# Query sides 4 to 7 of the first block kept in idle mixer buffers for all three tiles

## The chip, the cores and the metric

The kernel is one program on one core of a Trainium2 chip (the other cores are idle). The metric is the device time of one execution, in microseconds (us). The engines of the core are called PE (TensorE), DVE (VectorE), ACT (ScalarE), POOL (GpSimd) and SP (SyncE, which here only starts transfers); sixteen DMA engines move the data.

## What is computed

One layer of a decoder trunk for 1024 prompt tokens and 64 sample tokens, all in float32, with 1024 columns:

```
x <- LN1(alpha*x + Mixer(x))        # RG-LRU, short convolution and memory attention, three RMS norms, one output projection
x <- LN2(alpha*x + PEER(x))

def block(xb):                      # PEER: xb is one tile of 128 tokens
    qb = einsum('td,de->te', xb, wq).reshape(128, 8, 2, 128)       # 16 "sides": 8 heads x 2
    sk = einsum('thpd,hpkd->thpk', qb, keys)                       # scores against 128 keys
    v1, i1 = top_k(sk[:, :, 0], 16);  v2, i2 = top_k(sk[:, :, 1], 16)
    top_s, ci = top_k(v1[..., :, None] + v2[..., None, :], 16)     # 16 of 256 pairs
    e = i1[ci // 16] * 128 + i2[ci % 16]                           # 16 of 16384 experts per head
    act = gelu(einsum('td,thkd->thk', xb, u_tab[e]))
    return einsum('thk,thkd->td', softmax(top_s) * act, v_tab[e])
```

Each token reads 8 x 16 experts, and each expert is a row of u and a row of v, 8 KB together.

## The kernel before

**Tiles and blocks.** The 1088 tokens are nine tiles. Three blocks of three tiles (`BLOCKS`) go through the mixer and LN1. After that each tile goes through PEER.

**PEER and its slots.** A slot is one gather and what is done with it. In a gather (L718, POOL's queue) each of 128 partitions fetches the u and v rows of one expert, 1.05 MB in all, into one of eight ring buffers. DVE forms the dot products with u (L1695), ACT makes the gated weights (L1254 to L1261), PE sums the v rows (L1025), and this last step frees the ring buffer for the gather eight slots on. There are 1088 slots. Which rows are fetched is in `idxT`, which DVE writes (L1623) at the end of the routing of a unit of two heads: key scores on PE (`keyscores`, L966), top 16 on DVE (`route`, L1558 to L1616), and a selection on PE (`select`, L989).

**The order of work.** Every engine has a list `PLAN` of named steps with step numbers. Numbers from 0 are slots: the mixer of block 1 is worked off between the slots of tiles 0 to 2. Negative numbers stand for the front, in which block 0 goes through the mixer before any gather. There the order is written by hand (`FIRST_PE`, `FIRST_ACT`, `FIRST_DVE`). The end of these tables on PE reads

```
xt.0.0 xt.0.1 w0.0 w0.1 at.3 w0.2 av.3 as.4 w0.3 as.5 K0.0 at.4 w0.4 av.4 at.5 w0.5 av.5 R0 w0.6 nm.0.1 w0.7 S0.0
```

`xt` transposes the finished tile 0. `w0.k` is query side k for tile 0 alone, eight matmuls (L925). `as`, `at` and `av` are rounds of the attention for tiles 1 and 2 (scores L790, transposes L798, values L809), `K0.0` the key scores of unit 0, `S0.0` its selection. On DVE there stands `nz.3 no.1.1 no.2.1 ty.3 mx.4 nz.4 mx.5 T0.0.0`: `no.g.1` is the last step of RMS norm g for tiles 1 and 2 (a reciprocal, L1502, and products, L1505), `mx` and `nz` belong to the softmax (L1458, L1466), `T0.0.0` starts the routing of unit 0.

**Query sides of block 0.** Sides 0 to 7 of tile 0 come in the front (`w0`). Sides 8 to 15 of all three tiles (`wa`) and sides 0 to 7 of tiles 1 and 2 (`wq`) come between the slots, `wq` of side k at slot 46 + 4k. So the weights of sides 0 to 7 are read from memory twice, 512 KB each time.

**The window.** All streamed weights, in the order of their use (`W_USE`), go through three buffers `win` of 512 KB. SP starts load i once PE has used load i-3 (L584). SP works through its list in order: a wait of one entry holds all later ones. The mixer's work buffers `temps` (15 pieces of 392 columns) lie idle from the end of the norms of block 0 until block 1 begins, but for the queries `q_of(0, 0..1)` in their first 1024 columns.

Of the kernel before, what the change touches and what calls it, by code (L numbers as in the profile page):

```python
# [117 lines left out]
def put(eng, step, b, name, arg=0):  # L118
    PLAN[eng].append((step, b, name, arg))
# [124 lines left out]
def plan_first_block():  # L244

    at = {}
    for eng, table in (("pe", FIRST_PE), ("act", FIRST_ACT), ("dve", FIRST_DVE)):
        for i, token in enumerate(table.split()):
            name, *arg = token.split(".")
            if name == "half":  # L250
                arg = (arg[0], int(arg[1]))
            else:
                arg = tuple(int(a) for a in arg)
                arg = arg if len(arg) > 1 else arg[0] if arg else 0
            put(eng, LEAD + i, 0, name, arg)
            if eng == "pe":
                at[name, arg] = LEAD + i
    put("sp", LEAD - 6, 0, "xT")
    put("sp", at["kt", 1], 0, "kvo")
    for ti in range(3):  # L260
        put("sp", at["sC", CS - 1] + 1, 0, "zx", ti)
    put("sp", at["xt", (0, 1)], 0, "s1", 0)
    put("sp", at["w0", 3], 0, "b0")
    put("dve", 0, 0, "T0", (1, 1))
    put("act", 1, 0, "E0", 1)
    put("dve", 1, 0, "z", (1, 0))
    put("dve", 2, 0, "z", (2, 0))
    put("pe", 3, 0, "op", (1, 1))
    put("dve", 3, 0, "T0", (1, 2))
    put("pe", 5, 0, "S0", 1)  # L270
    put("dve", 6, 0, "I0", 1)
    put("act", 7, 0, "G0", 1)
    put("dve", 6, 0, "z", (1, 1))
    put("pe", 7, 0, "op", (2, 1))
    put("dve", 10, 0, "z", (2, 1))
    for ti in (1, 2):
        x = (7, 12)[ti - 1]
        plan_norm(0, ti, x)
        for hh in range(2):
            put("pe", x + 8 - ti + hh, 0, "xt", (ti, hh))  # L280
            put("act", x + 9 - ti + hh, 0, "xe", (ti, hh))
        if stored(ti):
            put("sp", int(x) + 6, 0, "s1", ti)
        else:
            put("act", x + 10, 0, "ro", ti)
    for side in range(8, SIDES):
        put("pe", 21 + 3 * (side - 8), 0, "wa", side)
        put("act", 21 + 3 * (side - 8) + 3, 0, "wa", side)
    plan_queries(0, 46, 4)
# [5 lines left out]
for _e in ("pe", "act", "dve"):  # L295
    PLAN[_e].sort(key=lambda x: x[0])
STREAMED = {"oq", "wq", "w0", "wa", "ss", "sv"} | {n for n, _ in IS_PROJ}
_began = {(b, *a): s for s, b, n, a in PLAN["pe"] if n == "half"}
W_USE = sorted([(_began.get((b, n, a), s), b, n, a) for s, b, n, a in PLAN["pe"] if n in STREAMED],
               key=lambda x: x[0])  # L300
for _i in range(len(W_USE)):
    PLAN["sp"].append((LEAD - 1 if _i < WIN else W_USE[_i - WIN + 1][0], W_USE[_i][1], "win", _i))
# [67 lines left out]
def build(nc, A, O):  # L370
    ctx = []

    def sem(name):
        s = nc.semaphore(name)
        ctx.append(s)
        return s.__enter__()

    def sb(name, shape, dt=F32):
# [23 lines left out]
    prob = [q_all[:, 0, i, :] for i in range(2)]  # L402
    probT = [q_all[:, 0, 2 + i, :] for i in range(2)]
    st_s = probT[1]
    qT = a.take(CM * 384).rearrange("p (c t) -> p c t", c=CM)
    kT = a.take(CM * NM).rearrange("p (c m) -> p c m", c=CM)
    vv = a.take(MC * D_MEM).rearrange("p (m n) -> p m n", m=MC)
# [61 lines left out]
    ld = {k: sem("ld_" + k) for k in ("consts", "par", "cvst", "scst", "wrg", "memT", "wkv", "ln", "ln2", "wout", "keys",  # L469
                                      "sel", "xT0", "xT1")}  # L470
    ld_win = [sem(f"ld_win{i}") for i in range(WIN)]
    ld_zx = [sem(f"ld_zx{i}") for i in range(3)]
    ld_x1b = [sem(f"ld_x1b{i}") for i in range(2)]
    st_kv, st_state, st_y = sem("st_kv"), sem("st_state"), sem("st_y")
# [12 lines left out]
    def x1_half(t, hf):  # L487

        if t < 6:
            return x1b[t % 2][:, hf * HALF:(hf + 1) * HALF]  # L490
        if t == TILES or hf == 0:
            return z_all[2][t - 6][:, 0:HALF]
        return turned[t - 6]

    def after(eng, who, b, name, arg=0):

# [11 lines left out]
    def x8(zone, b):  # L508

        return zone[:, 0:KD * cols(b)].rearrange("p (k t) -> p k t", k=KD)  # L510
# [27 lines left out]
    def scored(t, k):  # L538
        return UNIT.index((t, k)) + 1
# [40 lines left out]
    def _(sp):  # L580
# [24 lines left out]
        def load_x1(t):  # L605

            r0, xb = t * P, x1b[t % 2]
            sp.wait_ge(st_x1[t % 3], stores(t % 3, t))
            sp.dma_start(xb[:, 0:HALF], O["x1"][r0:r0 + P, 0:HALF]).then_inc(ld_x1b[t % 2], 16)
            sp.dma_start(xb[0:HP, HALF:], O["x1"][r0 + HP:r0 + P, HALF:]).then_inc(ld_x1b[t % 2], 16)  # L610
            sp.dma_start(xb[HP:P, HALF:], O["x1"][r0:r0 + HP, HALF:]).then_inc(ld_x1b[t % 2], 16)
# [11 lines left out]
        def run(b, name, arg):  # L623
            if name == "xT":
                if b:
                    after(sp, "pe", b - 1, *(("xt", (2, 1)) if b == 1 else ("oq", (1, 3))))
                    if b == 1:
                        for i in (0, 2):
                            sp.wait_ge(st_x1[i], stores(i, 2))
                        after(sp, "act", 0, "ro", 1)  # L630
                t0, n_ = BLOCKS[b][0], cols(b)
                for i in range(2):
                    ks = slice(i * KD // 2, (i + 1) * KD // 2)
                    load(f"xT{i}", zone1[:, ks.start * n_:ks.stop * n_],
                         A["xT"][:, KD * t0 + ks.start * n_:KD * t0 + ks.stop * n_])
            elif name == "win":
                if arg >= WIN:
                    weight(arg)
            elif name == "kvo":
                after(sp, "dve", 0, "kc", MC - 1)  # L640
                for c_ in range(MC):
                    sp.dma_start(O["kv"][c_ * P:(c_ + 1) * P, :], kvst[:, c_, :]).then_inc(st_kv, 16)
            elif name == "zx":
                after(sp, "pe", b, "sC", CS - 1)
                load(ld_zx[arg], z_all[b][arg], A["x_tok"][3 * b + arg])
            elif name == "s1":
                t = 3 * b + arg
                after(sp, "dve", b, "l2", (arg, 1))
                sp.dma_start(O["x1"][t * P:(t + 1) * P, :], z_all[b][arg]).then_inc(st_x1[arg], 16)
            elif name == "b0":  # L650
                load_x1(0)
            elif name == "ln":
                sp.wait_ge(k_mm, scored(3 * b - 2, 3))
                load("ln", ln1[0:1], A["ln"][0:2].unsqueeze(0))
            yield
# [68 lines left out]
    def _(pe):  # L724
# [9 lines left out]

        def landed(b, name, arg):

            i = W_AT[(b, name, arg)]
            pe.wait_ge(ld_win[i % WIN], 16 * (i // WIN + 1))
            return win[i % WIN]
# [10 lines left out]
        def run(b, name, arg):  # L750
# [96 lines left out]
            elif name == "nm":  # L847
# [3 lines left out]
                ks = GROUPS[g][1]  # L851
                for i, k in enumerate(ks):
                    after(pe, "act", b, "sq", (k, part))
                    last = mm(o_[:, 0:hi - lo], ones, sqb[k][:, lo:hi], start=i == 0, stop=i == len(ks) - 1)
                    if i == len(ks) - 1:
                        last.then_inc(stage["pe"], 1)
                    yield
# [168 lines left out]
                          v[:, hf * HALF:(hf + 1) * HALF], start=first, stop=final)  # L1026
            last.then_inc(used, 1)

        sqb = {6: xc0, 7: xc1, 0: gg0, 1: gg1, 2: gg2, 3: rb, 4: ib0, 5: ib1}
        mix = stepper(PLAN["pe"], run, lambda b, name: 0.33 if (b, name) == (0, "wq") else PE_PACE.get(name, 0))  # L1030
        for v in range(LEAD, 0):
            mix(v)
# [18 lines left out]
    @block.scalar  # L1051
    def _(act):
        A_ = nc.scalar.activation
        sqb = {6: xc0, 7: xc1, 0: gg0, 1: gg1, 2: gg2, 3: rb, 4: ib0, 5: ib1}
        rmsbuf = [qb, db, ab]
        HP = P // 2

        def past_block(b):

            after(act, "dve", b - 1, "sh", CS - 1)  # L1060
            for g in range(3):
                after(act, "pe", b - 1, "nm", (g, 1))
                after(act, "dve", b - 1, "no", (g, 1))
            if b == 1:
                act.wait_ge(k_mm, scored(0, 1))
            else:
                after(act, "pe", b - 1, "xt", (2, 1))
                for i in range(3):
                    act.wait_ge(st_x1[i], stores(i, 5))

        def run(b, name, arg):
# [72 lines left out]
            elif name == "sq":  # L1144
# [4 lines left out]
                    after(act, "dve", b, "ty", 1 if part == 0 else ROUNDS[b] if b == 2 else ROUNDS[b] - 1)  # L1149
                elif k >= 4:  # L1150
                    after(act, "dve", b, "sh", k - 4)
                ins = A_(sqb[k][:, lo:hi], x8(zone2, b)[:, k, lo:hi], ACT.Square)
            elif name == "rm":
                after(act, "pe", b, "nm", arg)
                g, part = arg
                lo, hi = span(b, part)
                ins = A_(rmsbuf[g][:, lo:hi], bank[nbank(b, g)][:, 0:hi - lo], ACT.Sqrt,
                         scale=1.0 / GROUPS[g][2], bias=eps[:, 0:1])
            elif name == "z":
                ti, half = arg  # L1160
# [66 lines left out]
        def copy_rep(g):  # L1227

            act.wait_ge(xr_mm, g + 1)
            if g >= 2:  # L1230
                act.wait_ge(dots, min(n for n in range(NSLOT) if SLOT[n][4] == g - 1))
            A_(xrep[g % 2], xr, ACT.Copy).then_inc(xr_cp, 1)  # L1232
# [47 lines left out]
    def _(dve):  # L1280
        V = nc.vector
        chain = Chain(dve, dve_c)
        link, did = chain.link, chain.did
        rmsbuf = [qb, db, ab]
        routes = {}
        did(V.memset(eps[:, 0:1], RMS_EPS))
        did(V.memset(eg[:, :], 0.0))
# [60 lines left out]
        def run(b, name, arg):  # L1348
# [148 lines left out]
            elif name == "no":  # L1497
                g, part = arg
                lo, hi = span(b, part)
                rs = rmsbuf[g][:, lo:hi]  # L1500
                after(dve, "act", b, "rm", arg)
                link(V.reciprocal(rs, rs))  # L1502
                yield
# [300 lines left out]
```

## Time and profile before

| | us |
|---|---|
| median of 3 executions | 3119.78 (3119.31 to 3120.51) |
| the profiled execution, whole | 3122.13 |
| its span, first to last instruction | 3120.3 |
| busy in the span: PE, DVE, ACT, POOL | 2499.9, 2148.7, 1319.5, 1281.3 |
| DMA queue of the gathers | 1140.92 MB of 1236.40 MB |
| mean granted clock of PE | 0.858 of full |

Matmuls are pipelined, so PE's busy time says little of how much work it could still take. The page cuts the span into 40 slices of 78 us; DMA is the mean busy share of the sixteen DMA engines, where a 9 is 90% or more.

### The profile page before, as it was taken

How to read it: one execution, taken by the hardware profiler on the slowest of the kernel's cores; microseconds unless marked ns; L12 is line 12 of the kernel's file. 1: busy time of each engine (PE TensorE's matmuls, PEld its weight loads, DVE VectorE, ACT ScalarE, POOL GpSimd, SP SyncE). 2: the span in 40 equal slices, each digit the busy share in tenths (PEclk: the TensorE clock that was granted, in tenths of full speed). 3: DMA queues.
4: the chain of work that ended last, by engine and by line, in shares of the span. 5: the costliest groups of instructions: out<-in, count | busy, mean ns of one | idle time of the engine just before them, and what ended most of it. 6: DMA issues, size and time to landing. Idle time of an engine off the chain costs nothing.

```text
span 3120.3 us, 35163 instructions
## 1 busy us (share of the span) xinstructions
PE 2499.9 (80%) x10252; PEld 733.4 (24%) x10252; DVE 2148.7 (69%) x4932; ACT 1319.5 (42%) x4052; POOL 1281.3 (41%) x1092
## 2 busy tenths in 40 slices
PE   9989988888887997888878879867667666767676
PEld 5633322222221332223322223311111111100010
DVE  3675778987756477887776686676667666664554
ACT  2334445555435343554543353343334333333333
POOL 0033443444454444444444444444444444444443
PEclk9999999999897998989989889976866767676767
DMA  5369999999999999999999999999999999999997
GB/s 218 134 262 399 408 420 418 388 411 420 418 420 415 420 420 420 412 403 402 419 420 415 420 384 419 421 421 422 421 420 410 421 415 422 407 419 419 421 410 316
DMA packets 184150, 1236.40 MB, mean 396 GB/s; under 512 B 21011, under 2 KB 21267, under 8 KB 44179
## 3 DMA queue, kind: packets, MB, share of 16 engines
q0 software_dynamic: 156672, 1140.92, 88.8%
q1 hardware_dynamic: 27062, 92.58, 7.7%
q8 instruction: 82, 1.34, 0.2%
q14 instruction: 110, 0.90, 0.1%
q10 hardware_dynamic: 224, 0.66, 0.1%
HBM read 1226.91 MB, written 7.17 MB: 395 GB/s over the span
## 4 chain that ended last, share of the span: by engine, by line
issue 28%; POOL 20%; DMA 5%; PE 2%; DVE 0%; POOLq 0%; ACT 0%; DVEq 0%; ACTq 0%
POOL arena L718 20%; DMA arena<-in_uv,idxT 5%; PE ps L1025 1%; PE ps L1007 0%; PE ps L966 0%; DVE arena L1695 0%; POOLq L710 0%; PE ps L938 0%; ACT wset L1261 0%; PE ps L745 0%; PE ps L971 0%; ACT gel L1256 0%; DVE arena L1633 0%; PE ps L781 0%; DVE arena L1647 0%
## 5 line engine op out<-in xcount | busy, mean ns | idle before, releaser
L718 POOL DMA_INDIRECT arena<-in_uv,idxT x1088 | 1281.1, 1177 | 1811.6 <-PE ps L1025 1553.0
L1695 DVE CUSTOM_DVE_ANT_0 arena<-arena 128x1024 f32<-128x1024 f32 x1088 | 1327.7, 1224 | 801.5 <-DMA arena<-in_uv,idxT 730.0
L1025 PE MATMUL ps<-arena,wset 128*32 128x512 f32 x4352 | 1374.9, 738 | 591.2 <-ACT wset L1261 588.6
L1256 ACT ACTIVATE gel<-acts 128x1 f32<-128x1 f32 x1088 | 219.0, 201 | 1426.4 <-DVE acts L1695 1425.2
L1025 PEld LDWEIGHTS ps<-arena,wset 128*32 128x32 f32 x4352 | 174.6, 118 | 1503.3 <-ACT wset L1261 1324.7
L1261 ACT ACTIVATE wset<-gated,gel 128x32 f32<-128x32 f32 x1088 | 349.6, 321 | 91.9 <-ACT gel L1256 2.2
L1254 ACT ACTIVATE gated<-arena,gT 128x32 f32<-128x32 f32 x1088 | 334.4, 307 | 0.1
L745 PE MATMUL ps<-arena 128*128 128x384 f32 (+1 forms) x768 | 304.8, 518 | 7.0 <-DMA arena<-in_w_in 7.0
L925 PE MATMUL ps<-arena 128*128 128x384 f32 (+3 forms) x896 | 289.9, 453 | 0.7 <-DVE small L1460 0.7
L1007 PE MATMUL ps<-arena 32*128 32x512 f32 x704 | 238.6, 759 | 3.3 <-ACT arena L1232 3.0
L925 PEld LDWEIGHTS ps<-arena 128*128 128x128 f32 x896 | 148.3, 193 | 199.2 <-issue 153.7
L1232 ACT ACTIVATE arena<-ps 128x1024 f32<-128x1024 f32 x176 | 177.6, 1009 | 32.5 <-PE ps L1007 32.3
L745 PEld LDWEIGHTS ps<-arena 128*128 128x128 f32 x768 | 135.9, 198 | 229.0 <-issue 179.4
L1007 PEld LDWEIGHTS ps<-arena 32*128 32x128 f32 x704 | 61.4, 213 | 153.6 <-issue 139.7
L1256 ACT ACT_TABLE_LOAD x75 | 96.2, 1283 | 1.3
L896 PE MATMUL ps<-arena 128*128 128x512 f32 x160 | 92.7, 662 | 0.0
L1695 DVE DVE_READ_ACCUMULATOR2_ANT acts<- 128x1 f32 x1088 | 89.0, 82 | 0.0
L1558 DVE MAX8 val<-ps 128x8 f32<-128x128 f32 x136 | 40.0, 294 | 10.3 <-PE ps L966 9.0
L875 PE MATMUL ps<-arena 128*128 128x512 f32 x96 | 44.0, 615 | 1.9 <-issue 1.9
L966 PE MATMUL ps<-arena 128*128 128x128 f32 x256 | 42.5, 316 | 1.0 <-ACT arena L1178 1.0
L1220 ACT ACT_TABLE_LOAD x33 | 42.3, 1283 | 0.6
L966 PEld LDWEIGHTS ps<-arena 128*128 128x128 f32 x256 | 35.9, 216 | 27.8 <-issue 21.9
(185 smaller groups left out, 1545.9 us busy)
## 6 DMA issues: line engine op xcount, KB each, us to landing
arena<-in_wq SPq DMA_DIRECT2D x56, 512.0 KB, 7.8
arena<-in_w_in SPq DMA_DIRECT2D x47, 512.0 KB, 7.9
arena<-in_uv,idxT POOLq DMA_INDIRECT x1088, 16.1
arena<-in_w_outs SPq DMA_DIRECT2D x24, 512.0 KB, 8.0
arena<-in_xT SPq DMA_DIRECT2D x4, 768.0 KB, 9.5
out_y<-arena SPq DMA_DIRECT2D x17, 128.0 KB, 9.5
arena<-in_wkv SPq DMA_DIRECT2D x1, 2048.0 KB, 15.3
scratch_x<-arena SPq DMA_DIRECT2D x4, 512.0 KB, 8.4
```

What stands on the lines that cost most here:

```text
L718: pool.indirect_dma_start(out=ring[n % RING], out_offset=None, in_=A["uv"], in_offset=bass.IndirectOffsetOnAxis(ap=idxT[t % 2][:, col:col ...
L745: last = mm(out_, w_[:, kk, :], x_[:, kk, :], start=kk == 0, stop=kk == KD - 1)
L896: last = mm(bank[MB[ti]], y_, w_[:, k2, :], start=k == 0, stop=k == KD - 1)
L925: last = mm(o_[:, 0:hi - lo], w_[:, k, :], x8(zone2, b)[:, k, lo:hi], start=k == 0, stop=k == KD - 1)
L966: last = mm(scores[u][:, si * NK:(si + 1) * NK], q_of(t, k)[:, si * P:(si + 1) * P], keysT[:, a_:a_ + NK], start=True, stop=True)
L1007: last = mm(xr[:, hf * HALF:(hf + 1) * HALF], sel_s[lo:lo + 32, m_, :], x1_half(t, hf)[lo:lo + 32, :], start=True, stop=True)
L1025: last = mm(ps[r0:r0 + 32, hf * HALF:(hf + 1) * HALF], wset[n % SETS][:, :], v[:, hf * HALF:(hf + 1) * HALF], start=first, stop=final)
L1232: A_(xrep[g % 2], xr, ACT.Copy).then_inc(xr_cp, 1)
L1254: A_(gated[n % SETS][:, :], masks[:, m_, :], ACT.Copy, scale=gT[t % 2][:, col:col + 1]).then_inc(weights, 1)
L1256: A_(gel[:, n % COLS:n % COLS + 1], acts[:, n % COLS:n % COLS + 1], ACT.Gelu).then_inc(gelus, 1)
L1261: A_(wset[n % SETS][:, :], gated[n % SETS][:, :], ACT.Copy, scale=gel[:, n % COLS:n % COLS + 1])\
L1695: V.tensor_tensor_reduce(out=ring[n % RING][:, 0:D], in0=ring[n % RING][:, 0:D], in1=xrep[g % 2], scale=1.0, scalar=0.0, op0=ALU.mult, op1 ...
```

## The change

Four buffers `held` are laid over columns 1024 to 5119 of `temps`. SP has a new entry `held` directly behind the store of tile 0 (`s1`): it waits for the norms of group LRU and group SC of tiles 1 and 2 (PE's `nm` and DVE's `no`) and then loads the weights of sides 4 to 7. `w0.4` to `w0.7` in the front and `wq.4` to `wq.7` between the slots read them there. These eight uses leave the window, so four loads of 512 KB fall away in all. The third norm of these tiles (memory, `G_MEM`) is computed late, so its squares and its root move to `xrep[1]`, and ACT's first copy into that buffer waits for this norm. ACT also waits for `wq.7` before it begins block 1.

```diff
@@ plan_first_block, on SP's list
     put("sp", at["xt", (0, 1)], 0, "s1", 0)
     put("sp", at["w0", 3], 0, "b0")
+    put("sp", at["xt", (0, 1)], 0, "held")
@@
+HELD = {(0, n, side) for n in ("w0", "wq") for side in range(4, 8)}
-W_USE = sorted([(_began.get((b, n, a), s), b, n, a) for s, b, n, a in PLAN["pe"] if n in STREAMED],
+W_USE = sorted([(_began.get((b, n, a), s), b, n, a) for s, b, n, a in PLAN["pe"] if n in STREAMED and (b, n, a) not in HELD],
@@
+    held = [temps[:, D + i * D:2 * D + i * D] for i in range(4)]
+    ld_held = [sem(f"ld_held{i}") for i in range(4)]
...
+    def square(b, k, part):
+        lo, hi = span(b, part)
+        if (b, part) == (0, 1) and k >= 6:
+            return xrep[1][:, (k - 6) * (hi - lo):(k - 5) * (hi - lo)]
+        return sqb[k][:, lo:hi]
+    def root(b, g, part):
+        lo, hi = span(b, part)
+        if (b, part, g) == (0, 1, G_MEM):
+            return xrep[1][:, 2 * (hi - lo):3 * (hi - lo)]
+        return [qb, db, ab][g][:, lo:hi]
@@ SP, run
+            elif name == "held":
+                for g in (G_LRU, G_SC):
+                    after(sp, "pe", 0, "nm", (g, 1))
+                    after(sp, "dve", 0, "no", (g, 1))
+                for i in range(4):
+                    load(ld_held[i], held[i], A["wq"][4 + i])
@@ PE, landed
+            if (b, name, arg) in HELD:
+                pe.wait_ge(ld_held[arg - 4], 16)
+                return held[arg - 4]
@@ ACT, past_block and copy_rep
             if b == 1:
                 act.wait_ge(k_mm, scored(0, 1))
+                after(act, "pe", 0, "wq", 7)
...
             act.wait_ge(xr_mm, g + 1)
+            if g == 1:
+                after(act, "dve", 0, "no", (G_MEM, 1))
```

On SP's queue, from the store of tile 0 in the front to the first loads of block 1, the kernel before has these rows (`in_wq` are weights of query sides, `in_w_in` of block 1's mixer, `scratch_x` the stored or reloaded tile, `pe_stage` and `dve_stage` the counters of finished steps):

```order
L649 DMA scratch_x<-arena 128x1024 [waits dve_stage]
L584 DMA arena<-in_wq 128x1024 [waits pe_stage] x3
L609 DMA arena<-scratch_x 128x512 [waits st_x1_0]
L610 DMA arena<-scratch_x 64x512
L611 DMA arena<-scratch_x 64x512
L584 DMA arena<-in_wq 128x1024 [waits pe_stage] x5
L649 DMA scratch_x<-arena 128x1024 [waits dve_stage]
L584 DMA arena<-in_ln 1x2048 [waits pe_stage]
L584 DMA arena<-in_wq 128x1024 [waits pe_stage] x14
L584 DMA arena<-in_w_in 128x1024 [waits pe_stage]
```

The same stretch of SP's queue in the changed kernel:

```order
L669 DMA scratch_x<-arena 128x1024 [waits dve_stage]
L604 DMA arena<-in_wq 128x1024 [waits pe_stage,dve_stage]
L604 DMA arena<-in_wq 128x1024 x3
L604 DMA arena<-in_wq 128x1024 [waits pe_stage] x3
L629 DMA arena<-scratch_x 128x512 [waits st_x1_0]
L630 DMA arena<-scratch_x 64x512
L631 DMA arena<-scratch_x 64x512
L604 DMA arena<-in_wq 128x1024 [waits pe_stage]
L669 DMA scratch_x<-arena 128x1024 [waits dve_stage]
L604 DMA arena<-in_ln 1x2048 [waits pe_stage]
L604 DMA arena<-in_wq 128x1024 [waits pe_stage] x10
L604 DMA arena<-in_w_in 128x1024 [waits pe_stage] x2
```

The four held loads now stand ahead of the three window loads `w0.2`, `w0.3` and `wa.8`; before, `w0.2`, `w0.3` and `w0.4` came directly behind the store. Later ten query loads stand where there were fourteen.

On PE in the front, from `at.4` over `w0.4` to `av.4`, the kernel before has these rows (`ld_win2` is the counter of the loads into window buffer 2):

```order
L798 MATMUL ps<-consts,arena 128x128 [waits dve_stage,act_stage]
L798 MATMUL ps<-consts,arena 128x128 x3
L925 MATMUL ps<-arena 128x128 [waits ld_win2,act_stage]
L925 MATMUL ps<-arena 128x128 x7
L809 MATMUL ps<-arena 64x128 [waits act_stage]
```

The same steps in the changed kernel:

```order
L827 MATMUL ps<-consts,arena 128x128 [waits dve_stage,act_stage]
L827 MATMUL ps<-consts,arena 128x128 x3
L954 MATMUL ps<-arena 128x128 [waits ld_held0,act_stage]
L954 MATMUL ps<-arena 128x128 x7
L838 MATMUL ps<-arena 64x128 [waits act_stage]
```

PE's order is the same in both kernels. Only the load that sides 4 to 7 wait for is another; `w0.2` waits for window buffer 0 in both.

## Rows read from the trace of the kernel before

**Rows 1.** The page, second part: 40 slices, DMA busy tenths and GB/s.

```profile
DMA  5369999999999999999999999999999999999997
GB/s 218 134 262 399 408 420 418 388 411 420 418 420 415 420 420 420 412 403 402 419 420 415 420 384 419 421 421 422 421 420 410 421 415 422 407 419 419 421 410 316
```

**Rows 2.** Waits of the span: who for whom, us in total, times, longest us.

```profile
DVE arena L1695 <- DMA arena<-in_uv,idxT: 730.0, 647, 3.0
...
POOL arena L718 <- DVE idxT L1623: 180.6, 5, 175.1
```

**Rows 3.** Stretches: length, busy PE, PEld, DVE, ACT, POOL, then clock, DMA share, GB/s.

```profile
240.00:404.00 164.00, 161.86 (x710) 60.96 (x708) 110.82 (x291) 74.97 (x221) 68.91 (x58) 0.98 1.00 404
...
404.00:3091.00 2687.00, 2105.49 (x8589) 550.14 (x8588) 1881.14 (x4269) 1148.85 (x3618) 1182.44 (x1007) 0.84 1.01 415
```

**Rows 4.** L1695's waits for gathers (us, times), in 240 to 404 and 404 to 500.

```profile
  DMA arena<-in_uv,idxT: 7.6, 7
...
  DMA arena<-in_uv,idxT: 18.5, 14
```

**Rows 5.** SP's queue in order of time: start, us, what it issued.

```profile
139.84 0.33 SPq L649 DMA_DIRECT2D scratch_x<-arena  x1
140.21 0.43 SPq L584 DMA_DIRECT2D arena<-in_wq  x1
...
143.31 2.12 SPq L584 DMA_DIRECT2D arena<-in_wq  x2
...
244.56 139.29 SPq L584 DMA_DIRECT2D arena<-in_wq  x14
```

**Rows 6.** DVE in order of time, 139 to 156 us.

```profile
139.00 0.75 DVE L1542 SCALAR_TENSOR_TENSOR arena<-arena,mv 128x512 f32<-128x512 f32 x1
...
149.88 0.88 DVE L1505 SCALAR_TENSOR_TENSOR arena<-arena,par 128x256 f32<-128x256 f32 x2
...
151.37 0.69 DVE L1458 TENSOR_REDUCE small<-ps 128x2 f32<-128x512 f32 x1
...
154.31 0.69 DVE L1458 TENSOR_REDUCE small<-ps 128x2 f32<-128x512 f32 x1
...
155.11 0.29 DVE L1558 MAX8 val<-ps 128x8 f32<-128x128 f32 x1
```

**Rows 7.** PE in order of time, 144.9 to 152.5 us: at.3, w0.2, av.3, as.4, as.5.

```profile
144.90 0.60 PE L798 MATMUL ps<-consts,arena 128*128 128x128 f32 x4
145.34 1.95 PE L925 MATMUL ps<-arena 128*128 128x128 f32 x16
147.22 1.09 PE L809 MATMUL ps<-arena 128*64 128x128 f32 x8
148.23 1.13 PE L790 MATMUL ps<-arena 64*128 64x256 f32 x4
...
151.39 1.13 PE L790 MATMUL ps<-arena 64*128 64x256 f32 x4
```

**Rows 8.** DMA issues, us to landing: issued alone at 156.95; 42.7 to 43.3; 46.6 to 47.2.

```profile
arena<-in_wq SPq DMA_DIRECT2D x1, 512.0 KB, 3.2
...
arena<-in_w_outs SPq DMA_DIRECT2D x1, 512.0 KB, 6.0
...
arena<-in_w_outs SPq DMA_DIRECT2D x1, 512.0 KB, 11.2
```

**Rows 9.** DVE and POOL in order of time: the first index and the first gather.

```profile
175.10 0.19 DVE L1623 CAST idxT<-ps 128x32 uint32<-128x32 f32 x1 [1.43 <-PE ps L989]
...
175.58 1.07 POOL L718 DMA_INDIRECT arena<-in_uv,idxT  x1 [175.13 <-DVE idxT L1623]
```

**Rows 10.** PE's at.5 and w0.5 behind its longest gap of the front, then a stretch (columns of rows 3).

```profile
162.77 1.09 PE L798 MATMUL ps<-consts,arena 128*128 128x128 f32 x4 [4.84 <-DVEq L1322]
163.65 3.62 PE L925 MATMUL ps<-arena 128*128 128x128 f32 x16
...
163.00:164.00 1.00, 1.00 (x6) 1.00 (x6) 0.94 (x2) 0.10 (x1) 0.00 (x0) 0.50 0.00 0
```

More of the change, by code:

```diff
@@ L493, in x1_half @@
         return turned[t - 6]
+    sqb = {6: xc0, 7: xc1, 0: gg0, 1: gg1, 2: gg2, 3: rb, 4: ib0, 5: ib1}
+    def square(b, k, part):
[8 more added lines that the diff above has]
+        return [qb, db, ab][g][:, lo:hi]
     def after(eng, who, b, name, arg=0):
@@ L853, in run @@
                     after(pe, "act", b, "sq", (k, part))
-                    last = mm(o_[:, 0:hi - lo], ones, sqb[k][:, lo:hi], start=i == 0, stop=i == len(ks) - 1)
+                    last = mm(o_[:, 0:hi - lo], ones, square(b, k, part), start=i == 0, stop=i == len(ks) - 1)
                     if i == len(ks) - 1:
@@ L1027, in combine @@
             last.then_inc(used, 1)
-        sqb = {6: xc0, 7: xc1, 0: gg0, 1: gg1, 2: gg2, 3: rb, 4: ib0, 5: ib1}
         mix = stepper(PLAN["pe"], run, lambda b, name: 0.33 if (b, name) == (0, "wq") else PE_PACE.get(name, 0))
@@ L1053, in _ @@
         A_ = nc.scalar.activation
-        sqb = {6: xc0, 7: xc1, 0: gg0, 1: gg1, 2: gg2, 3: rb, 4: ib0, 5: ib1}
-        rmsbuf = [qb, db, ab]
         HP = P // 2
@@ L1151, in run @@
                     after(act, "dve", b, "sh", k - 4)
-                ins = A_(sqb[k][:, lo:hi], x8(zone2, b)[:, k, lo:hi], ACT.Square)
+                ins = A_(square(b, k, part), x8(zone2, b)[:, k, lo:hi], ACT.Square)
             elif name == "rm":
@@ L1156, in run @@
                 lo, hi = span(b, part)
-                ins = A_(rmsbuf[g][:, lo:hi], bank[nbank(b, g)][:, 0:hi - lo], ACT.Sqrt,
+                ins = A_(root(b, g, part), bank[nbank(b, g)][:, 0:hi - lo], ACT.Sqrt,
                          scale=1.0 / GROUPS[g][2], bias=eps[:, 0:1])
@@ L1283, in _ @@
         link, did = chain.link, chain.did
-        rmsbuf = [qb, db, ab]
         routes = {}
@@ L1499, in run @@
                 lo, hi = span(b, part)
-                rs = rmsbuf[g][:, lo:hi]
+                rs = root(b, g, part)
                 after(dve, "act", b, "rm", arg)
```

## The prediction, made before the changed kernel was run

> **What bounds the kernel now.** I first read the page's 40 slices [rows 1]: for some 240 us the DMA engines are partly idle, and from the fourth slice to the last but one they are 90% busy or more, at up to about 420 GB/s. Then the waits [rows 2]: DVE's dot products wait 730.0 us in 647 places for gathered rows, and POOL waits once for 175.1 us, for the first index. So the kernel is a front of 175.6 us ahead of the first gather [rows 9], a ramp, and a long stream. Who sets the pace of the stream is read from its stretches [rows 3] and from what L1695 waits for [rows 4]. From 240 to 404 us PE is busy for 161.86 of 164 us while the DMA share is 1.00, and DVE waits only 7.6 us for gathers: PE paces the slots, with the DMA engines full beside it. From 404 us on DVE waits for gathers again and again (18.5 us by 500), and to 3091 us the DMA share is 1.01: the DMA engines pace it, and a byte less is time less. What lies ahead of the first gather is paid in full: no gather can start earlier, and PE's, DVE's and ACT's steps behind it are the same in number and order.
>
> **What the change saves: four loads.** Four loads of 512 KB, 2.10 MB, leave the row of fourteen that SP issues from 244.56 to 383.85 us and just behind it [rows 5]. The loads that stay, those of block 1, move up by four places there; they waited for nothing that the trace shows as late. At 420 GB/s, the rate of the full slices [rows 1], 2.10 MB take 5.0 us. The removed loads lie where PE sets the pace, so none of it is seen at once. But the DMA engines are full there too, so the ring is better filled when they take over the pace at 404 us, and the 18.5 us that DVE waits for gathers in the next 96 us [rows 4] have room for 5.0 us less. I take **-5.0 us**. Bounds: 0, if other waits step in at once (ACT's weights, DVE's mixer steps of block 1), and -5.4 us at 388 GB/s, one of the lower slices of rows 1. The Trainium skill (DMA: Bandwidth & Descriptors, Where 436 GB/s comes from) says that between HBM and SBUF the HBM side binds at about 358 GB/s. By that estimate the four loads would be worth 5.9 us. The trace disagrees: it holds 420 GB/s.
>
> **What the change adds in the front: a wait on SP.** Before, SP issued the store of tile 0 at 139.84 us, as soon as DVE had finished that tile (139.00 + 0.75), the load of `w0.2` at 140.21, and those of `w0.3` and `w0.4` between 143.31 and 145.43 [rows 5]. `w0.2` ran on PE at 145.34, right behind `at.3` [rows 7], so its load was just in time. Now the entry `held` stands between that store and the load of `w0.2`. It waits for DVE's `no.2.1`, whose last two products end at 149.88 + 0.88 = 150.76 us [rows 6]. Nothing ahead of `no.2.1` on DVE depends on `w0.2` (it needs `nz.3` and roots that ACT made earlier), so this time stays, and there is no circle. SP issues the first held load at about 150.9.
>
> The load of `w0.2` is then the fifth in SP's queue. A load issued alone lands 3.2 us later [rows 8]. In a burst they land one behind the other: the first load of the output projection, issued at 42.8, took 6.0 us, the eighth, issued at 46.8, took 11.2, so seven more loads landed (46.8 + 11.2 - 42.8 - 6.0)/7 = 1.31 us apart [rows 8]. So `w0.2` lands at 150.9 + 3.2 + 4 x 1.31 = **159.3 us**, and `w0.3` 1.3 us behind it, in time. PE is done with `at.3` at 145.5 and stands idle for nearly 14 us. Behind it on PE wait `av.3`, `as.4`, `w0.3`, `as.5`, `K0.0`; on DVE, through them, `mx.4`, `mx.5` and the whole routing of unit 0, which ends in the first index; and POOL waits for that.
>
> How late is the routing? Before, from the start of `w0.2` to the end of `as.5` were 151.39 + 1.13 - 145.34 = 7.2 us of PE work [rows 7]. Its clock also falls: behind a gap of 4.84 us `w0.5` took 3.62 us for the sixteen records that took 1.95 in `w0.2`, at a granted clock of 0.50, that is 1.2 of 2.4 GHz [rows 10]. Behind a gap of 14 us I add the same 3.62 - 1.95 = 1.7 us once. So `as.5` ends at 159.3 + 7.2 + 1.7 = 168.2 and `mx.5` starts there. It started at 154.31 before [rows 6]: **+13.9 us**. The other path, `mx.4` behind `as.4` and then the same DVE steps as before, is no later: `as.4` ends 148.23 + 1.13 - 145.34 = 4.0 us behind the start of `w0.2`, 5.7 with the slow clock, at 165.0, against 151.37: +13.6. From `mx.5` on, T0.0.0 (155.11 before, right behind `mx.5`) to the first index at 175.10 is a chain on DVE with its own durations, and all of it moves by 13.9 us [rows 6, 9]. Bounds: without the slow clock +12.2. If the loads of the burst took 1.9 us each, the 3.62 - 1.95 of the clock came twice, or both: up to 4 x 0.6 + 1.7 = 4.1 more, +18.0; I count half of that as likely.
>
> **Edits at nothing.** `held` needs four issues of 0.43 us [rows 5], which lie inside the burst's landing times. The reloads of tile 0 (for the first replication, L1007) come behind seven loads, at about 154 us, and would land near 164; they are needed 14 us later than before too. Sides 4 to 7 land ahead of `w0.2` and are never late. Squares and roots in `xrep[1]` are the same instructions at another place. ACT's wait in `copy_rep` for `no.0.1` is met: that step directly follows the first index on DVE (175.21 to 177.9 before), and the copy comes with slot 1, behind the first dot product. ACT's wait for `wq.7` ahead of block 1 is met, since PE has `wq.7` ahead of block 1's first projection, for which ACT waits anyway. If one of these covers were gone it would cost one step of PE or ACT, about 1 us.
>
> **Sum.** +13.9 - 5.0 = **+8.9 us**. On the profiled span, 3120.3 + 8.9 = 3129.2, with 1.8 us around it as before 3131.0. That execution was 2.35 us above the median, so on the median it is 3119.8 + 8.9 = **3128.7 us**.
>
> **Rivals.**
>
> A, not slower: SP passes the entry early. If the norms of tiles 1 and 2 were done when SP comes to `held` (140.2), `w0.2` would land at 140.2 + 8.4 = 148.6 instead of being used at 145.34: +3.3 us, and with the saving -1.7, so 3118.1. The balance turns where the delay is 5.0 us, so where `no.2.1` ends 8.9 us earlier, before 142 us. Against it stands that its last product ends at 150.76 [rows 6] and that `nz.3` ahead of it is itself bound by the attention. For it speaks only that the steps around could be placed differently by the missing window waits; the order shows none. 0.03.
>
> B, slower still: the saving does not come. PE paces the slots where the loads are removed [rows 3, 4], and if ACT or DVE paces them right after, the full rings are worth nothing: +13.9, 3133.7. For it: DVE waits only 18.5 us of 96 for gathers. Against: those waits are three times the saving. 0.15.
>
> C, on the edge of no change: the load of `w0.2` is not held up by the four ahead of it, only issued late, at 150.9 + 4 x 0.43 = 152.6, and lands 3.2 us later at 155.8: 3.5 us less delay, +10.4 - 5.0 = +5.4, so 3125.2. The burst speaks against it: loads issued about 0.56 us apart landed 1.31 us apart [rows 8]. The Trainium skill (DMA: Bandwidth & Descriptors, Queues, rings and completion order) says that completion is not first in, first out per issuing engine; it also says that each DMA engine takes its descriptors in ring order, which leaves little of this. 0.07.
>
> D, faster: the front is not delayed at all, since the held loads are in truth issued at another place, and the saving is larger than its bytes, -7 or more (3113). The rows of the order speak against it. 0.02.
>
> **How the numbers follow.** The forecast has 0.73. Its own range is from +12.2 - 5.4 = +6.8 to +16 - 3 = +13, about 3127 to 3133; C and B reach to 3125.2 and 3133.7. The clock of PE in the later stream moves with the phase of its gaps and can add or take 1 us. I give **3125 to 3135**; outside are A, D and the ends of the forecast. 0.2% is 6.2 us, about what a measurement of this kernel can tell from no change, so the border is 3126.0. Slower: 0.15 of B and nearly all of the forecast, 0.86. Within 0.2%: A, C and the lowest part of the forecast, 0.12. Faster: 0.02.
>
> **What would show it.** SP's first held load at about 150.9 us instead of a query load at 140.2. A gap of about 14 us on PE ahead of the third group of query matmuls in the front, ended by a load of `in_wq`, then matmuls at a granted clock of 0.50. The first gather at about 189.5 us instead of 175.58. Gathers' waits on DVE between 418 and 515 us smaller by some 5 us, and 2.1 MB less read in all. If the first gather comes at 189.5 and the end does not move by 9, the second part is wrong; if the first gather comes before 187, the burst or the clock is. The forecast as a whole is wrong if PE has no gap at `w0.2`.

## The result, and the profile after

| | median, us | runs |
|---|---|---|
| kernel before | 3120.51 | 7 (3119.31 to 3121.71) |
| changed kernel | 3132.48 | 7 (3127.21 to 3135.20) |

The ratio is 1.0034, with a 95% interval of 1.0025 to 1.0043: the change costs 10.6 us (7.8 to 13.4). The interval is that of the ratio; the medians themselves lie 12.0 apart. The forecast was +8.9 us and 3128.7, with a range of 3125 to 3135. The profiled execution of the changed kernel has a span of 3130.5 us, 10.2 more than before, and took 3132.34 us as a whole. The program moved 1234.31 MB instead of 1236.40, so the 2.1 MB are gone.

SP's queue in order of time, changed kernel (start, us, what it issued; answers to [rows 5]):

```profile
139.84 0.33 SPq L669 DMA_DIRECT2D scratch_x<-arena  x1
150.91 3.26 SPq L604 DMA_DIRECT2D arena<-in_wq  x7
154.22 0.45 SPq L629 DMA_DIRECT2D arena<-scratch_x  x1
```

The store of tile 0 comes as before. Then SP waits for 11 us, and issues seven loads in one go: the four held ones, `w0.2`, `w0.3` and `wa.8`. PE in order of time (answers to [rows 7]):

```profile
144.91 0.60 PE L827 MATMUL ps<-consts,arena 128*128 128x128 f32 x4
160.62 3.75 PE L954 MATMUL ps<-arena 128*128 128x128 f32 x16 [15.12 <-DMA arena<-in_wq]
164.31 1.18 PE L838 MATMUL ps<-arena 128*64 128x128 f32 x8
165.42 1.13 PE L819 MATMUL ps<-arena 64*128 64x256 f32 x4
166.47 2.05 PE L954 MATMUL ps<-arena 128*128 128x128 f32 x16
168.46 1.13 PE L819 MATMUL ps<-arena 64*128 64x256 f32 x4
```

`w0.2` starts 15.3 us later than before, behind a gap of 15.12 us that a transfer of `in_wq` ends, and takes 3.75 us instead of 1.95. DVE in order of time (`mx.5` and the first step of the routing; answers to [rows 6]):

```profile
169.62 0.69 DVE L1486 TENSOR_REDUCE small<-ps 128x2 f32<-128x512 f32 x1 [0.24 <-PE ps L819]
...
170.71 0.30 DVE L1586 MAX8 val<-ps 128x8 f32<-128x128 f32 x1 [0.19 <-PE ps L995]
```

And POOL's first gather (answers to [rows 9]):

```profile
190.50 1.08 POOL L744 DMA_INDIRECT arena<-in_uv,idxT  x1 [190.05 <-DVE idxT L1651]
```

The first gather comes 14.9 us later. The clock of `w0.2` fell in the gap, yet `mx.5` is no later than `w0.2` itself (169.62 - 154.31 = 15.3): before, `mx.5` began 1.8 us behind the end of `as.5` (152.52), now it begins right behind it (169.59), so this slack took the 1.8 us up. About half a microsecond is regained at the selection `S0.0`. Before, DVE had its input ready at 173.67, but PE came to it at 174.31, behind `w0.7`. Now PE starts it at 189.25, 0.15 us behind DVE.

The later gathers are affected by something else too. The seventh waits for PE's thirty-two matmuls of L875 (L904 in the changed kernel), which PE starts behind the routing. In the profile of the kernel before, and in the changed one:

```profile
178.03 15.67 PE L875 MATMUL ps<-arena 128*128 128x512 f32 x32 [1.89 <-issue]
```

```profile
192.95 13.97 PE L904 MATMUL ps<-arena 128*128 128x512 f32 x32 [1.89 <-issue]
```

In their first 6 us the granted clock was 0.71 before and 1.00 in the changed kernel, with the same gap ahead of them; no run shows why. All later runs but experiment 6 show 13.97 us too. So the profile of the kernel before has lost 1.7 us here that the change has no part in, and from the seventh gather on every lateness against it is 1.7 us too small: in the changed kernel 14.9 us up to the sixth gather, 13.2 at the seventh.

In the stream, the waits of L1723 (DVE's dot products) for gathers in the changed kernel, 255 to 419 us and 419 to 515 us (answers to [rows 4]), and the same two kinds of stretch as in [rows 3], 15 us later:

```profile
  DMA arena<-in_uv,idxT: 11.2, 5
...
  DMA arena<-in_uv,idxT: 6.7, 7
```

```profile
255.00:419.00 164.00, 159.89 (x699) 60.26 (x700) 107.28 (x282) 71.48 (x215) 68.03 (x56) 0.98 0.99 404
419.00:3103.00 2684.00, 2115.84 (x8603) 555.74 (x8601) 1884.01 (x4280) 1152.48 (x3626) 1165.89 (x1008) 0.84 1.01 415
```

Behind 419 us DVE waits 6.7 us for gathers where it waited 18.5. Ahead of it, DVE waits 11.2 us instead of 7.6. Both stretches together have 8.2 us less of these waits, where some 5 were forecast. Block 1's first weights are now issued at 368.12 us instead of 393.81, with the late front taken off some 40 us or twelve slots earlier. That these loads cause the longer waits ahead of 419 us is likely, but was not tested.

The best view of the whole is a comparison slot by slot: POOL's rows are the gathers in order, so the 61st row is slot 60 and the 141st is slot 140. In the kernel before and in the changed one these are:

```profile
353.81 1.35 POOL L718 DMA_INDIRECT arena<-in_uv,idxT  x1 [1.38 <-PE ps L1025]
...
579.29 0.94 POOL L718 DMA_INDIRECT arena<-in_uv,idxT  x1 [0.30 <-issue]
```

```profile
367.74 1.35 POOL L744 DMA_INDIRECT arena<-in_uv,idxT  x1 [1.38 <-PE ps L1054]
...
587.95 0.94 POOL L744 DMA_INDIRECT arena<-in_uv,idxT  x1 [0.30 <-issue]
```

The changed kernel is 13.9 us late at slot 60 and 8.7 at slot 140. They differ by 5.3 us, where 5.0 were forecast. So both parts of the working can be seen apart: the front, and the saving.

### The profile page after: what moved, and what is told of

Its sections match the earlier page's. It is cut to its first block, busy times and chain, and to the rows that moved or that the text cites. A ratio compares the mean times of both kernels' runs of the same rounds, so it can differ in the third digit from the quotient of the medians.

```text
span 3130.5 us, 35163 instructions
## 1 busy us (share of the span) xinstructions
PE 2505.3 (80%) x10252; PEld 738.3 (24%) x10252; DVE 2147.9 (69%) x4932; ACT 1319.8 (42%) x4052; POOL 1265.0 (40%) x1092
## 2 busy tenths in 40 slices
DMA packets 183574, 1234.31 MB, mean 394 GB/s; under 512 B 20947, under 2 KB 21203, under 8 KB 43603
## 4 chain that ended last, share of the span: by engine, by line
issue 28%; POOL 19%; DMA 5%; PE 3%; DVE 1%; POOLq 0%; ACT 0%; DVEq 0%; ACTq 0%
POOL arena L744 19%; DMA arena<-in_uv,idxT 5%; PE ps L1054 1%; PE ps L1036 0%; PE ps L995 0%; DVE arena L1723 0%; POOLq L736 0%; PE ps L967 0%; PE ps L871 0%; ACT wset L1290 0%; ACT gel L1285 0%; DVE arena L1530 0%; PE ps L1000 0%; PE ps L883 0%; PE ps L774 0%
## 5 line engine op out<-in xcount | busy, mean ns | idle before, releaser
L744 POOL DMA_INDIRECT arena<-in_uv,idxT x1088 | 1264.8, 1163 | 1839.4 <-PE ps L1054 1564.5
L1723 DVE CUSTOM_DVE_ANT_0 arena<-arena 128x1024 f32<-128x1024 f32 x1088 | 1327.3, 1224 | 797.5 <-DMA arena<-in_uv,idxT 716.2
L774 PEld LDWEIGHTS ps<-arena 128*128 128x128 f32 x768 | 135.7, 198 | 230.1 <-issue 180.6
L1723 DVE DVE_READ_ACCUMULATOR2_ANT acts<- 128x1 f32 x1088 | 89.0, 82 | 0.0
L1018 PE MATMUL ps<-consts,eg 128*32 128x16 f32 x2176 | 37.5, 191 | 11.2 <-issue 10.7
L904 PE MATMUL ps<-arena 128*128 128x512 f32 x96 | 42.3, 595 | 1.9 <-issue 1.9
## 6 DMA issues: line engine op xcount, KB each, us to landing
arena<-in_wkv SPq DMA_DIRECT2D x1, 2048.0 KB, 15.3
```

What stands on the lines that cost most here:

```text
L744: pool.indirect_dma_start(out=ring[n % RING], out_offset=None, in_=A["uv"], in_offset=bass.IndirectOffsetOnAxis(ap=idxT[t % 2][:, col:col ...
L774: last = mm(out_, w_[:, kk, :], x_[:, kk, :], start=kk == 0, stop=kk == KD - 1)
L1723: V.tensor_tensor_reduce(out=ring[n % RING][:, 0:D], in0=ring[n % RING][:, 0:D], in1=xrep[g % 2], scale=1.0, scalar=0.0, op0=ALU.mult, op1 ...
```

## The experiments

Each kernel's times stand beside runs of the kernel before on the same chip (medians 3120.51 for the row "changed", 3122.09 for e1 to e4, 3121.69 for e5 to e8). "Late" is the start of a slot's gather in the profiled execution less that of the kernel before in its own profile above. A negative figure is early. From the seventh gather on, 1.7 us of every row but experiment 6 (e7) are the lower clock of L875 in the profile of the kernel before; the column "slots 60 to 140" lies behind that and is free of it.

| kernel | slot 0 late | slot 60 late | slot 140 late | last gather late | slots 60 to 140, us | whole: us (95% interval) |
|---|---|---|---|---|---|---|
| before | 0 | 0 | 0 | 0 | 225.5 | |
| changed | 14.9 | 13.9 | 8.7 | 11.3 | 220.2 | +10.6 (7.8 to 13.4) |
| changed, again (e8) | 14.8 | 13.6 | 10.3 | 11.5 | 222.2 | +11.2 (6.9 to 15.6) |
| held later (e1) | -0.7 | -0.4 | -6.0 | -2.7 | 219.9 | -4.7 (-7.5 to -1.9) |
| front only (e2) | 14.9 | 14.3 | 14.8 | 17.8 | 226.0 | +16.9 (12.5 to 21.2) |
| wait only (e3) | 8.3 | 7.2 | 7.2 | 7.6 | 225.5 | +11.2 (7.2 to 15.6) |
| 56 matmuls (e4) | 17.0 | 17.5 | 13.5 | 12.1 | 221.5 | +11.2 (7.2 to 15.3) |
| 74 matmuls (e6) | 14.2 | 13.9 | 9.0 | 10.9 | 220.5 | one execution |
| four more (e5) | -0.6 | -1.6 | 3.1 | 4.9 | 230.1 | +6.2 (3.4 to 9.1) |
| eight fewer (e7) | -0.2 | 0.3 | -11.5 | -12.8 | 213.7 | -10.0 (-13.7 to -6.6) |

The last column is the ratio less one, times the median of the kernel before. Three profiles have all loads (before, e2, e3) and take 225.5 to 226.0 us for slots 60 to 140; five have four fewer (changed, e8, e1, e4, e6) and take 219.9 to 222.2.

**1. The saving without the wait.** The entry `held` is moved behind the loads of `w0.2` and `w0.3`:

```diff
-    put("sp", at["xt", (0, 1)], 0, "held")
+    put("sp", at["w0", 1] + 0.5, 0, "held")
```

> The changed kernel with one number altered: the entry held stands behind the loads of w0.2 and w0.3 in SP's list instead of ahead of them. My theory (the front pays for SP's wait, the stream gains by four loads fewer): w0.2 runs at about 145.3 us again, the held loads are issued at about 150.9, the first lands at 154.2 ahead of w0.4 (154.97), the first gather starts at 175.6 (before 175.58, changed kernel 190.50), and the whole is 5 us under the kernel before, about 3115.5. Rival (the saving is hidden beside PE or given back later): the first gather at 175.6 too, but the whole at 3119 to 3121.

Measured: 3118.3 us against 3122.09, ratio 0.9985 (0.9976 to 0.9994). PE in order of time (`at.3`, `w0.2`) and POOL's first gather:

```profile
144.64 0.60 PE L827 MATMUL ps<-consts,arena 128*128 128x128 f32 x4
145.07 1.95 PE L954 MATMUL ps<-arena 128*128 128x128 f32 x16
```

```profile
174.92 1.08 POOL L744 DMA_INDIRECT arena<-in_uv,idxT  x1 [174.47 <-DVE idxT L1651]
```

No gap, no late gather, and the stretch from slot 60 to 140 is 5.5 us shorter than before. The whole is 4.7 us under the kernel before by the ratio, where 5 were expected. So what made the change slow is the place of one entry in SP's list, and this version beats both kernels.

**2. The wait without the saving.** `wq.4` to `wq.7` are streamed again:

```diff
-HELD = {(0, n, side) for n in ("w0", "wq") for side in range(4, 8)}
+HELD = {(0, "w0", side) for side in range(4, 8)}
...
-                after(act, "pe", 0, "wq", 7)
```

> The changed kernel, but wq.4 to wq.7 come through the window again, so that only w0.4 to w0.7 read the held buffers: the wait in the front is there, the saving is not. My theory: first gather at 190.5, the whole 14 to 15 us over the kernel before, about 3135, so some 5 us over the changed kernel. Rival (four loads fewer are worth nothing): the same time as the changed kernel, 3127 to 3133.

Measured: 3137.68 us, ratio 1.0054 (1.0040 to 1.0068). The first gather starts at 190.52, and from slot 60 to 140 it takes 226.0 us, like the kernel before. By the ratios it is some 6 us slower than the changed kernel, with intervals that just meet (12.5 to 21.2 and 7.8 to 13.4). So the front costs its 15 us in full, to about 2 us (14.8 late at slot 140, 17.8 at the last gather), and the shorter stretch of the changed kernel comes from the four loads alone.

**3. The wait without the burst.** In the kernel before, SP waits at the same place, and loads nothing there:

```diff
+    put("sp", at["xt", (0, 1)], 0, "stop")
...
+            elif name == "stop":
+                for g in (G_LRU, G_SC):
+                    after(sp, "pe", 0, "nm", (g, 1))
+                    after(sp, "dve", 0, "no", (g, 1))
```

> The kernel before, with SP waiting at the place of held for the same steps of PE and DVE, but loading nothing there; eight sides stream twice as before. It parts the wait from the burst of four loads. My theory (the loads stand one behind the other in SP's queue): w0.2 is issued at about 150.9 alone, lands at 154.1 and runs there, first gather 14.9 - 6.5 = 8.4 us later than before, at about 184, the whole at about 3129. Rival (the burst costs nothing, a late issue is all): w0.2 would run at 160 and the first gather start at 190 here too.

Measured: 3132.4 us, ratio 1.0036 (1.0023 to 1.0050). SP, PE and POOL in order of time:

```profile
150.72 1.28 SPq L585 DMA_DIRECT2D arena<-in_wq  x3
```

```profile
154.09 3.75 PE L930 MATMUL ps<-arena 128*128 128x128 f32 x16 [8.85 <-DMA arena<-in_wq]
```

```profile
183.87 1.07 POOL L723 DMA_INDIRECT arena<-in_uv,idxT  x1 [183.42 <-DVE idxT L1628]
```

`w0.2` is issued at 150.72 and runs at 154.09. The first gather is 8.3 us late, where 8.4 were expected. So of the 14.9 us the wait makes 8.3, and the four loads queued ahead of `w0.2` the other 6.6. The whole came out at +11.2, where some 8 were expected, but its interval takes in the 8.3; from slot 60 to 140 nothing is gained or lost.

**4. A busy PE in the gap.** Matmuls of the identity with itself stand ahead of `w0.2`, first 56 of them, then 74. (The trace has two records for each float32 matmul, so 112 and 148.)

```diff
+                if (name, arg) == ("w0", 2):
+                    for _ in range(56):
+                        mm(o_[:, 0:P], ident, ident, start=True, stop=True)
```

> The changed kernel, with 56 matmuls of the identity with itself ahead of w0.2 on PE, into the bank that w0.2 then overwrites: PE is busy in the gap of 15.1 us. My theory (1.7 us of the delay is the clock that fell in the gap): w0.2 takes 1.95 us instead of 3.75, the first gather starts at about 188.8 instead of 190.5, and the whole is 1 to 2 us under the changed kernel, if a difference that small can be seen. Rival (the clock costs nothing on the way to the first index): first gather at 190.5.

The 56 did not settle it. In this run the load came later:

```profile
145.10 12.67 PE L954 MATMUL ps<-consts 128*128 128x128 f32 x112
162.16 3.78 PE L957 MATMUL ps<-arena 128*128 128x128 f32 x16 [4.39 <-DMA arena<-in_wq]
```

A gap of 4.39 us was left, the clock fell in it, and `w0.2` took 3.78 us. The first gather came at 192.62, later than either theory had it (188.8 and 190.5). The trace records the landing of each load in sixteen parts. Fifteen parts of this load were there by 160.39, about as in the changed kernel, and one at 162.11 only. Why is open. The whole, 3134.08 us with a ratio of 1.0036 (1.0023 to 1.0049), can't be told from the changed kernel.

> As the run with 56 matmuls of the identity ahead of w0.2, but 74 of them, since in that run the load landed later and PE still had a gap of 4.4 us. 74 take about 16.8 us, to about 161.9. My theory (the fallen clock costs 1.7 us): no gap over 1 us, w0.2 in 1.95 us at full clock, and from the start of w0.2 to the first gather 28.2 us, 1.7 less than the 29.9 of the changed kernel (160.62 to 190.50). Rival: 29.9 us from w0.2 to the first gather with the clock at full speed as well.

With 74 of them, PE and POOL in order of time:

```profile
145.04 16.69 PE L954 MATMUL ps<-consts 128*128 128x128 f32 x148
161.56 1.95 PE L957 MATMUL ps<-arena 128*128 128x128 f32 x16
```

```profile
189.75 1.08 POOL L744 DMA_INDIRECT arena<-in_uv,idxT  x1 [189.29 <-DVE idxT L1654]
```

`w0.2` takes 1.95 us, and from its start to the first gather it is 189.75 - 161.56 = 28.2 us instead of 190.50 - 160.62 = 29.9. The other runs with the fallen clock took 29.6 (e8) to 30.5 us (with 56 matmuls) for the same stretch. So the fallen clock is worth 1.7 us of the delay against the changed kernel, and 1.4 to 2.3 against these. (One execution, 3131.95 us; the whole says nothing here, as 1.7 us is less than its spread.)

**5. Four loads more.** In the kernel before, the weights of sides 4 to 7 are loaded once more into idle memory and read by nobody:

```diff
+    for i in range(4):
+        put("sp", 54 + 4 * i, 0, "more", i)
...
+            elif name == "more":
+                for g in (G_LRU, G_SC):
+                    after(sp, "dve", 0, "no", (g, 1))
+                load(ld_more[arg], temps[:, D + arg * D:2 * D + arg * D], A["wq"][4 + arg])
```

> The kernel before with four loads of 512 KB more: the weights of sides 4 to 7 are also loaded into the idle part of temps, one each at slots 54, 58, 62 and 66, and read by nobody (ACT waits for them before block 1). The front is untouched. My theory (from 404 us on the DMA engines set the pace, and 2.10 MB are worth 5.0 us at 420 GB/s): first gather at 175 to 176, the whole 5 us over the kernel before, the lateness of the gathers against before near 0 at slot 60 and +5 to +6 from slot 110 on. Rival (PE sets the pace where the loads lie, so they are free): no difference beyond 1 us at any slot.

Measured: 3127.74 us against 3121.69, ratio 1.0020 (1.0011 to 1.0029). Slots 60 to 140 take 4.6 us more. The lateness itself missed what was expected, with -1.6 at slot 60 and +3.0 at slot 110 instead of near 0 and +5 to +6: the 1.7 us of the seventh gather are in both. The bytes are paid for in this direction too.

**6. Eight loads fewer.** In the version of experiment 1, `wq.0` to `wq.3` read the held buffers as well, so this kernel leaves out the weights of sides 0 to 3 for tiles 1 and 2 and uses those of sides 4 to 7 in their place. Their gathers fetch as many rows, but other ones:

```diff
-HELD = {(0, n, side) for n in ("w0", "wq") for side in range(4, 8)}
+HELD = {(0, n, side) for n in ("w0", "wq") for side in range(4, 8)} | {(0, "wq", side) for side in range(4)}
...
-                pe.wait_ge(ld_held[arg - 4], 16)
-                return held[arg - 4]
+                pe.wait_ge(ld_held[arg % 4], 16)
+                return held[arg % 4]
```

> The version with held behind the loads of w0.2 and w0.3, and in it wq.0 to wq.3 read the held buffers too (so tiles 1 and 2 use the weights of sides 4 to 7 for sides 0 to 3: that part of the computation is not the reference's). Eight loads fewer than the kernel before. My theory (each load is worth its bytes): twice the saving, 10 to 12 us at slot 140 and 9 to 11 us in the whole, about 3111 where the kernel before takes 3121. Rival (the first four fill the rings, and past that PE sets the pace, so more is worth nothing): the same as with four fewer, 4 to 6 us under the kernel before.

Measured: 3112.03 us, ratio 0.9968 (0.9956 to 0.9979), and 11.8 us less from slot 60 to 140. Here are slots 60 and 140 of this kernel on POOL:

```profile
354.09 1.35 POOL L744 DMA_INDIRECT arena<-in_uv,idxT  x1 [1.38 <-PE ps L1054]
...
567.78 0.93 POOL L744 DMA_INDIRECT arena<-in_uv,idxT  x1 [0.30 <-issue]
```

The saving has doubled. Four more give 230.1 us, none 225.7 (the mean of three profiles), four fewer 220.9 (of five) and eight fewer 213.7: 1.1, 1.2 and 1.8 us for each load of 512 KB, and 1.37 over all twelve, where 1.25 is what its bytes take at 420 GB/s. That the last four come out dearer may be scatter, as there is one profile of each end, or the other rows; no run parts these. The rival, that PE's pace caps the saving, is out for up to eight loads.

**7. The changed kernel once more.**

> The changed kernel itself, once more on the chip of these runs: its time here against the others of this call. My theory: first gather at 190.5, the whole 9 to 11 us over the kernel before. Rival (its first measurement was the chip's): within 6 us.

Measured: 3132.67 us, ratio 1.0036 (1.0022 to 1.0050), first gather at 190.34. Slots 60 to 140 take 3.3 us less than before, and 5.3 less in the first profile. So a single profile is good for the saving to about 2 us.

## Why the prediction was right

**What bounds the kernel: right.** The front is paid in full: 14.9 us in the first gather are 14.8 at slot 140 and 17.8 at the last gather in experiment 2, which has the wait without the saving. A byte less is time less (experiments 1, 5 and 6).

**The wait on SP: right, to the microsecond.** 150.9 was forecast for the first held load, and it was issued at 150.91. Nothing ahead of it on DVE had moved.

**The landing of `w0.2`: the mechanism was right, the size was not.** The working had 3.2 + 4 x 1.31 us behind 150.9, so 159.3. PE started on it at 160.62, so from the first landing (154.23, 3.3 us behind its issue) it was 6.4 us, or 1.6 for each load. The term taken from the burst of output projection weights was 1.3 us too small. The trace shows where it went. The four held loads were complete at 154.23, 155.59, 157.94 and 159.21, and `w0.2` at 160.49. Three of the four steps took the 1.3 to 1.4 us of the forecast, and the one from the second to the third load took 2.35. The trace records the landing of each load in sixteen parts, and PE's wait ended only with the last. From the third load to the sixth, the last part came 1.4 to 1.5 us behind the first part (in the first load 0.3). The first gather is 14.9 us late instead of 13.9 by this: 1.4 more at `mx.5`, less what was regained by the selection. The forecast had DVE's chain move as a whole from `mx.5` on, and missed that PE, not DVE, held up the selection before.

**The clock: right.** 1.7 us were forecast, `w0.2` took 3.75 - 1.95 = 1.8 more, and the run with 74 matmuls gives 1.7 for the path to the first gather. The slack of 1.8 us ahead of `mx.5` is in the forecast too, without being named: it sets the new end of `as.5` against the old start of `mx.5`.

**The saving: right.** -5.0 was forecast; from slot 60 to 140 it was -5.3 and -3.3 in two profiles of the changed kernel and -5.5 in experiment 1, and -4.8 as the difference of the means of five and three profiles. The whole kernel of experiment 1 shows -4.7, and experiment 2 is some 6 us above the changed kernel. It came as described: none of it shows at slot 72 (14.4 late), where PE still paces the slots, and all of it at slot 96 (9.3). In between, at slot 80, the lateness goes up to 17.9. The Trainium skill (DMA: Bandwidth & Descriptors, Where 436 GB/s comes from) would have the HBM side bind at about 358 GB/s; the stream ran at 415 GB/s over 2684 us, and the trace decides.

**The sum.** 14.9 at the first gather, 13.9 at slot 60, less 5.3: 8.7 at slot 140, where +8.9 was forecast for the end. That these two are so near is partly luck: the front cost 1.0 us more than forecast, and the lower clock of L875 in the profile of the kernel before took 1.7 off. The last gather is 11.3 late in that execution. This drift of 2.7 us behind slot 140 is not explained. Experiments 1 and 2 have a drift of the same size (-6.0 to -2.7, 14.8 to 17.8), experiment 3 next to none, and experiment 6 and the run with 56 matmuls one of the other sign. The seven executions of the changed kernel span 8 us themselves, the seven of the kernel before 2.4. No run here was made to part these. The prediction's remark that the clock of PE in the later stream can add or take 1 us was not tested either; in the seven executions the mean granted clock was 0.856 to 0.863.

**The rivals.** A (SP passes the entry early) and D are out by the time of the first held load. B (no saving) is out by experiments 1, 2, 5 and 6. C (the load of `w0.2` is only issued late) is out by the changed kernel itself, where it landed at 160.49 and not at 155.8, and by experiment 3: without the four loads ahead of it `w0.2` ran at 154.09, with them at 160.62.

**The covers.** Sides 4 to 7 were never late, and the reloads of tile 0 at 154.2 us held nobody up. In experiment 1 the first held load landed at 153.94, and `w0.4` ran at its old place, at 154.70.

## What to carry to other kernels

A queue that issues prefetches in order turns every wait in it into a wait of all loads behind it. Before an entry with a wait goes into such a list, ask what is prefetched just behind it and when that is needed: here a place two loads further down made a loss of 10.6 us into a gain of 4.7. Where the DMA engines set the pace, removed bytes can be priced at the measured rate, even if they lie in a stretch that another engine paces; a table of the same slot in both traces shows when the gain arrives, long before the total can. It takes more than one profile of the kernel before: here one group of matmuls at a lower clock shifted all of its later slots by 1.7 us.

## What was not expected of the hardware

The load of `w0.2` landed when more than the bytes of the five loads had moved. Here is the stretch from the burst's start to PE's start on `w0.2` in the changed kernel (columns of [rows 3]):

```profile
151.00:160.60 9.60, 0.00 (x0) 0.01 (x1) 0.00 (x0) 0.00 (x0) 0.00 (x0) 0.50 0.91 349
```

9.6 us at 349 GB/s are 3.35 MB, 6.4 loads of 0.524 MB, when the fifth was complete. So loads behind it had taken part of the engines' time before it was done. The landings of the sixteen parts show the same: those of `w0.2` came from 159.04 to 160.49, and the first part of `w0.3`, the load behind it, was there at 160.31. The first parts of the seven loads came 1.26 to 1.32 us apart throughout (153.89, 155.15, 156.47, 157.76, 159.04, 160.31, 161.61), the step that the forecast used; what it lacked is the lag of the last part. The Trainium skill (DMA: Bandwidth & Descriptors, Queues, rings and completion order) says that completion is not first in, first out per issuing engine; the trace agrees for the parts, while the seven loads as wholes landed in the order of their issue. A load's landing in a burst from an idle queue was therefore later than the count of loads ahead of it says, here by 1.3 us. What holds the last part back is open.
